# DeltaNet's last head: output weights and turned output in places of their own, and two products of the head in front kept for the turn

## The chip, the cores and the metric

The kernel runs on one core of one Trainium2 chip. The metric is the device time of the whole program in microseconds (us), median of several runs, lower is better. All tensors are float32. The core has a matrix engine (TensorE, in the rows PE, with its weight loads as PEld), a vector engine (DVE), a scalar engine (ACT), a general engine (POOL) and an engine that mostly issues transfers (SP). Each engine runs its own instructions strictly in order; semaphores tie them together. ACT, SP and POOL can issue DMA transfers, which then run beside everything else (ACTq and SPq in the rows). Sums of TensorE are made in eight banks (`ps[0]` to `ps[7]`, "bank" in the rows).

## The reference

Two layers of an encoder over 512 rows of 1024 numbers. Layer 0 mixes the rows with a bidirectional gated DeltaNet, layer 1 with latent attention; behind each mixer stand a residual sum with a layer norm, a mixture of 16 experts, and another residual sum with a norm. The change touches the end of the DeltaNet mixer:

```python
o = _rmsnorm_f32(o, norm_w) * jax.nn.silu(z)          # per head, 128 wide
y = o.reshape(bsz, seqlen, DN_V_DIM) @ w_out          # 16 value heads x 128 -> 1024
x = _layernorm(DEEPNORM_ALPHA * x + y, ln1_g[i], ln1_b[i])
y = _grouped_moe(x, router_w, router_bias, w_gate[i], w_up[i], w_down[i])
```

`z` is one more projection of the input (`x @ w_in`), `w_out` is 2048 x 1024, and the product with it is summed head by head into the residual rows. The mixture picks 2 of 16 experts for each row, so it can begin only when all residual rows, with the last head in them, have gone through the norm and the router.

## The kernel before, in words

`delta_net` goes over eight key heads (0 to 7), each with two value heads. A head's `body(i, uses)` on TensorE is, in order: `make_z` (the z projection, 32 instructions of `128x256`, line 610, from the weights `wz`); three levels of `make_x`, `make_v` and `make_y`, which turn solved 16x16 blocks into the whole triangular inverse (lines 648, 663, 655); four steps of the recurrence in both directions (lines 698, 699, 716, 724, 728); and `turn_o`, which transposes the gated output `zs` (line 737). While a recurrence step runs, TensorE also takes pieces of the product of the head in front with its output weights, eight pieces y0 to y7 for a head (`make_y_of`, `project_out`, line 576, four instructions of `128x512` each in the trace): `between_steps` gives two slots in each step. The list `of_step` leaves two slots empty, and then y6 and y7 are made before `turn_o`. Which head has which list is in `dn_uses` and `body`: heads 1 to 5 (MAIN) and head 7 (LAST) fill all eight slots, head 6 (NEXT_TO_LAST) fills six and makes y6 and y7 between its last step and its turn.

Head 7 has no head behind it that could carry its own product. Behind its turn it makes eight pieces "end0" to "end7" with nothing in between, and from end3 on the transposes of finished residual rows (line 1607) and the router's products (lines 1623, 1628) stand between them. Just before its turn TensorE makes a sum of router weights (line 752, `128x64`).

Buffers: the turned output of a head is `oT`, the output weights of a head are `wo` = `t["wd"][:, 2]`, loaded in two halves by ACT (`load_output`, lines 946), each half when the additions of the head in front have read past it. ACT's `take_o` (line 956) copies the turned output from its bank into `oT` once the product that read the old one is done. The z weights of head i+1 are loaded by ACT (`load_z`, line 950) behind the second square of head i's output. Expert weights have four seats (`wgu`, the gate and up halves of 1 MB each, and `wd`, 1 MB). DeltaNet uses these seats as scratch: `ring[2]`, seat 2 of `wgu`, holds `th`, `later`, `dec` and `kqm`. SP fills the seats with experts 0 to 3 as DeltaNet lets go of them: expert 0's gate and up at the convolution of head 7, then 1, then 2 (line 478), last 3 (line 484). The first pass of the mixture needs experts 0 and 1, the second 1 and 2, the third 2 and 3 (96 places an expert, 128 rows a pass).

The solved blocks reach TensorE through memory: SP stores `A` (`take_blocks`, line 414), reads it back in rows (line 417), POOL solves them (`solve`), SP stores the result (line 422), and when POOL has cleared `forms`, SP and ACT place it there in 64-byte pieces (`place_blocks`, line 378).

Order within an engine is the order of the code; there is no scheduler.

Of the kernel before, what the change touches and what calls it, by code (L numbers as in the profile page):

```python
# [12 lines left out]
P = 128  # L13
D = 1024
# [113 lines left out]
def dn_uses(following, projecting, earlier):  # L128

    last = not following  # L130
    names = list(GATES)
    for l in range(BASE, LEVELS):
        names += [(f"X{l}{h}", 4 + h) for h in range(2)]
        for h in range(2):
            names.append((f"V{l}{h}", 2 + h))
        if l < LEVELS - 1:
            names += [(f"Y{l}{h}", 6 + h) for h in range(2)]
    if following:
        names += SCORES + PREPARE
    if earlier:  # L140
        names += OUTPUT if projecting or last else OUTPUT[:6]
    for s in range(4):
        for d in range(2):
            if s:
                names.append((f"kq{s}{d}", 4 + d))
            names += [(f"w{s}{d}", 2 + d), (f"os{s}{d}", 6 + d)]
    if following and not projecting:
        names += OUTPUT_END
    names += TURN_O
    if projecting:  # L150
        names += PROJECT
    if last:
        names += [(f"end{n}", n % 2) for n in range(8)]
    return Uses(names)
# [21 lines left out]
def delta_net(nc, t, dram):  # L176
# [10 lines left out]
    with ExitStack() as ctx:  # L187
# [16 lines left out]
        wo = t["wd"][:, 2]  # L204
        tapr = sb("tapr", [P, 2, P])
# [37 lines left out]
        o_in = [sem(f"o_in{n}") for n in range(2)]  # L243
# [137 lines left out]
        def _(sp):  # L381
# [86 lines left out]
            load_gate_up(sp, t, dram, 0, 0)  # L468
            take_blocks(NK - 1)
# [7 lines left out]
            sp.wait_ge(qkd_ready, NK * 4)  # L477
            load_gate_up(sp, t, dram, 0, 2)
# [6 lines left out]
            load_down(sp, t, dram, 0, 3)  # L485

        @block.tensor
        def _(pe):
# [78 lines left out]
            def project_out(uses, name, i, head, n, h):  # L567
                tt, half = (n // 2, n % 2) if name == "end" else (n % TT, n // TT)
                if n == 0 and h == 0:
                    pe.wait_ge(o_in[0], (head + 1) * 16)  # L570
                    pe.wait_ge(oT_ready, 1 + head * 2 + 2)
                if n == (1 if name == "end" else 4) and h == 0:
                    pe.wait_ge(o_in[1], (head + 1) * 16)
                if h == 0:
                    begin(uses, f"{name}{n}", i)
                mm = pe.matmul(ps[uses.at[f"{name}{n}"][0]][:], oT[:, h, tt], wo[:, h, half * 512:(half + 1) * 512], start=h == 0, stop=h == 1)  # L576
                if h:
                    done(mm, uses, f"{name}{n}")
# [20 lines left out]
            def body(i, uses):  # L599
# [84 lines left out]
                if not earlier:  # L684
                    between_steps = [(lambda s=s: make_z(s, (0, KD - 2 if s < 3 else KD)), lambda s=s: make_z(s, (KD - 2, KD)) if s < 3 else None) for s in range(4)]
                elif projecting or not following:
                    between_steps = [(lambda s=s: make_y_of(2 * s), lambda s=s: make_y_of(2 * s + 1)) for s in range(4)]
                else:
                    of_step = ((0, 1), (2, None), (3, 4), (5, None))
                    between_steps = [tuple((lambda n=n: make_y_of(n)) if n is not None else (lambda: None) for n in both) for both in of_step]  # L690
# [59 lines left out]
                else:  # L750
                    for k in range(KD):
                        mm = pe.matmul(ps[3][:, 0:4 * NE], ones, wba[:, k], start=k == 0, stop=k == KD - 1)
                    mm.then_inc(weights_summed, 1)
                    turn_o()
                    for n in range(8):
                        for h in range(2):
                            project_out(uses, "end", i, i, n, h)
                        if n in (3, 5, 7):
                            rows.turn(pe, n // 2 - 1)
                        if n == 7:  # L760
                            rows.route_sum(pe, 0)
                        if n in (5, 7):
                            rows.route_parts(pe, n // 2 - 2)
# [23 lines left out]
        def _(act):  # L787
# [99 lines left out]
            def body(i, uses):  # L887
# [7 lines left out]

                if earlier:
                    if following:
                        act_silu(i + 1, 3)
                    z_tanh(0)
                for l in range(BASE, LEVELS):  # L900
# [14 lines left out]
                    if earlier and l == BASE + 1:  # L915
                        z_tanh(1)
                if following:
# [30 lines left out]
                def load_z(n):  # L948
                    off = Z_OFF + n * 2 * P
                    act.dma_start(wz[:], w_dram[:, :, off:off + 2 * P] if isinstance(n, int) else w_dram[:, :, bass.ds(off, 2 * P)]).then_inc(z_in, 16)  # L950

                def take_o():
                    for h in range(2):
                        bank = got(uses, f"oT{h}", i)
                        act.wait_ge(y_ready, 1 + i * 8)
                        act.mul(oT[:, h].rearrange("p t n -> p (t n)"), bank[:], nw[:, 0:1]).then_inc(oT_ready, 1)

                load_output(0)
                square_o(1)
                if following:  # L960
                    load_z(i + 1)
                    take_gates(i + 1)
                    move_keys(i + 1)
                if projecting or not following:
# [179 lines left out]
        def _(dve):  # L1144
# [162 lines left out]
            def body(i, uses):  # L1307
# [107 lines left out]
                add_first, add_then = ((0, 2, 3, 5), (1, None, 4, None)) if following and not projecting else ((0, 2, 4, 6), (1, 3, 5, 7))  # L1415
# [64 lines left out]
                if following and not projecting:  # L1480
# [1571 lines left out]
```

## Time and profile before

| what | value |
|---|---|
| median of 3 runs | 1397.2 us (1396.18 to 1398.2) |
| span of the profiled execution, first to last instruction | 1397.5 us |
| TensorE busy | 1324.2 us, 95% of the span |
| DVE busy | 790.1 us, 57% |
| ACT, POOL busy | 350.8 us, 303.4 us |
| mean granted TensorE clock | 0.978 |

The profile is of one execution, whose own time is given as its span alone; it lies inside the runs' own spread. A row of the timeline has the start and the length in us, the engine, the line, the operation, what it wrote and read, the number of merged instructions and, in brackets, how long the engine had been idle before and what ended that. A matmul's length holds the tail of its pipeline, so the distance from one start to the next is the better price. In a window, PEclk is the granted share of TensorE's full clock of 2.4 GHz: 1.00 is 2.4 GHz, 0.50 is 1.2 GHz.

### The profile page before, as it was taken

The page shows a single profiled execution, that of the slowest core. Times are in us where ns is not written, and L with a number is a line of the kernel's source. Part 1 is how long each engine was busy: PE and PEld are TensorE (multiplying, and loading weights), DVE is VectorE, ACT ScalarE, POOL GpSimd, SP SyncE. Part 2 cuts the span into 40 slices and gives each one's busy share as a digit, 9 for nine tenths or more (in the row PEclk, how much of TensorE's full clock was granted, in tenths as well). Part 3 has the DMA queues.
Part 4 walks back from the last instruction along what each step waited for, and adds up shares of the span by engine and source line. Part 5 has one row for each costly group of instructions (what it writes and reads, how often), then busy time and mean ns, then how long its engine had stood idle before and what let it go on. Part 6 is the DMA issues. An engine that isn't in the chain of part 4 may idle for free. (4 is left out here: it accounts for less than half of the span.)

```text
span 1397.5 us, 22511 instructions
## 1 busy us (share of the span) xinstructions
PE 1324.2 (95%) x8070; PEld 760.1 (54%) x8070; DVE 790.1 (57%) x1733; ACT 350.8 (25%) x785; POOL 303.4 (22%) x536
## 2 busy tenths in 40 slices
PE   8979999999999999999988999999999999899995
PEld 5448575765757657576756333345445454533332
DVE  2856667676676767666557343274344455644227
ACT  3322322223222222323212222113332222222210
POOL 2254416044250432505002000131000000200025
PEclk9989999999999999999989999999999999899998
DMA  6440414306042160522732999860211119299973
GB/s 211 127 108 14 113 53 131 91 28 176 28 144 78 44 183 6 151 67 76 246 121 76 353 409 412 328 229 1 74 42 43 41 50 369 109 356 413 413 296 116
DMA packets 173479, 220.97 MB, mean 158 GB/s; under 512 B 57376, under 2 KB 107936, under 8 KB 173408
## 3 DMA queue, kind: packets, MB, share of 16 engines
q1 hardware_dynamic: 134464, 166.05, 34.4%
q10 hardware_dynamic: 33856, 35.92, 7.6%
q0 software_dynamic: 5088, 18.02, 3.6%
q8 instruction: 47, 0.77, 0.2%
q14 instruction: 24, 0.20, 0.0%
HBM read 185.63 MB, written 34.34 MB: 157 GB/s over the span
## 5 line engine op out<-in xcount | busy, mean ns | idle before, releaser
L528 PE MATMUL bank<-xT,wgu 128*128 128x512 f32 x448 | 196.5, 597 | 2.7 <-DVE wgu L1226 2.7
L2083 PE MATMUL bank<-wgu,moe_xgT 128*32 128x512 f32 x1536 | 169.8, 594 | 1.0 <-issue 0.7
L528 PEld LDWEIGHTS bank<-xT,wgu 128*128 128x128 f32 x448 | 84.5, 191 | 104.5 <-issue 104.5
L1226 DVE SCALAR_TENSOR_TENSOR wgu<-bank,taps,wgu 128x510 f32<-128x510 f32 (+1 forms) x128 | 95.6, 747 | 65.5 <-ACT wgu L825 59.8
L576 PE MATMUL bank<-wd,oT 128*128 128x512 f32 x256 | 123.6, 609 | 2.4 <-DMA wd<-dn_w_out 1.4
L610 PE MATMUL bank<-wd,xT 128*128 128x256 f32 x512 | 120.7, 386 | 1.6 <-DMA wd<-dn_w_in 1.6
L2083 PEld LDWEIGHTS bank<-wgu,moe_xgT 128*32 128x32 f32 x1536 | 49.1, 110 | 103.5 <-issue 92.0
L610 PEld LDWEIGHTS bank<-wd,xT 128*128 128x128 f32 x512 | 95.8, 192 | 17.3 <-issue 2.9
L2118 PE MATMUL bank<-wd,moe_hidT 128*32 128x512 f32 x768 | 87.0, 593 | 2.4 <-DVE moe_hidT L2368 1.2
L2364 DVE TENSOR_TENSOR moe_hid<-moe_silu,bank 128x256 f32<-128x256 f32 x24 | 10.1, 421 | 126.1 <-ACT moe_silu L2207 126.1
L1679 POOL DMA_INDIRECT wgu<-slots_y,fetch x8 | 11.3, 1416 | 274.4 <-DMA slots_y<-moe_y_rows 260.4
L576 PEld LDWEIGHTS bank<-wd,oT 128*128 128x128 f32 x256 | 46.9, 195 | 40.3 <-issue 36.2
L2935 DVE TENSOR_REDUCE mla_mx<-bank 128x1 f32<-128x512 f32 x32 | 21.9, 686 | 74.4 <-PE bank L2702 74.4
L934 ACT ACTIVATE vs<-bank,gb 128x128 f32<-128x128 f32 x96 | 30.6, 377 | 125.2 <-PE bank L716 125.2
L2118 PEld LDWEIGHTS bank<-wd,moe_hidT 128*32 128x32 f32 x768 | 25.4, 110 | 56.7 <-issue 56.4
L171 POOL TENSOR_TENSOR mla_row_rstd<-mla_row_mv,masks 128x1 f32<-128x1 f32 x8 | 1.5, 190 | 235.0 <-DVE mla_row_mv L1567 235.0
L2201 ACT ACTIVATE moe_xgT<-bank,gain_cols 128x128 f32<-128x128 f32 x104 | 39.2, 457 | 46.9 <-PE bank L2133 32.6
L2919 DVE SCALAR_TENSOR_TENSOR res<-bank,mla_inv,res 128x512 f32<-128x512 f32 x64 | 45.8, 747 | 8.1 <-PE bank L2755 5.6
L1324 DVE TENSOR_TENSOR res<-res,bank 128x512 f32<-128x512 f32 x64 | 43.1, 675 | 12.2 <-PE bank L576 12.0
L2731 PE MATMUL bank<-mla_wo,late 128*128 128x512 f32 x112 | 49.9, 599 | 0.0
L1093 POOL TENSOR_TENSOR wd<-wgu 128x512 f32<-128x512 f32 x32 | 46.7, 1490 | 0.0
L825 ACT ACTIVATE wgu<-bank,taps 128x512 f32<-128x512 f32 x28 | 19.3, 688 | 107.9 <-PE bank L528 107.9
(356 smaller groups left out, 2277.0 us busy)
## 6 DMA issues: line engine op xcount, KB each, us to landing
wgu<-moe_w_gate SPq DMA_DIRECT2D x32, 1024.0 KB, 12.8
wgu<-moe_w_up SPq DMA_DIRECT2D x32, 1024.0 KB, 14.6
wd<-moe_w_down SPq DMA_DIRECT2D x32, 1024.0 KB, 15.2
wgu<-dn_w_in SPq DMA_DIRECT2D x32, 512.0 KB, 4.1
slots_x<-gains SPq DMA_DIRECT2D x5, 1920.0 KB, 10.3
wd<-dn_w_out ACTq DMA_DIRECT2D x16, 512.0 KB, 4.1
xT<-slots_x ACTq DMA_DIRECT2D x16, 512.0 KB, 8.0
wgu<-gate_rows SPq DMA_DIRECT2D x14, 512.0 KB, 5.0
```

The lines of the kernel that those rows point to most:

```text
L528: mm = pe.matmul(bank[:], wqkv[:, ct, k], xT[:, k], start=k == 0, stop=k == KD - 1)
L576: mm = pe.matmul(ps[uses.at[f"{name}{n}"][0]][:], oT[:, h, tt], wo[:, h, half * 512:(half + 1) * 512], start=h == 0, stop=h == 1)
L610: mm = pe.matmul(bank[:, (n % 2) * 256:(n % 2) * 256 + 256], xT[:, k, tt * P:(tt + 1) * P], wz[:, k], start=k == 0, stop=k == KD - 1)
L934: ins = act.mul(vs[:, d, h], bank[:, h * P:(h + 1) * P], gb[:, COEF * TT + tt, d, h:h + 1])
L1093: nc.gpsimd.tensor_tensor(qkd[:, 2 * d + h], dec[:, h], kqm[:, d], ALU.mult).then_inc(qkd_ready, 1)
L1226: ins = nc.vector.scalar_tensor_tensor(out=conv[:, ct, lo:hi], in0=bank[:, lo + d:hi + d], scalar=w[:, j:j + 1], in1=conv[:, ct, lo:hi], o ...
L1324: nc.vector.tensor_tensor(y, y, bank[:], ALU.add).then_inc(y_ready, 1)
L2083: mm = pe.matmul(ps[2][seats].rearrange("p (a f) -> p a f", a=2), xgT[:, j % ROW_BUFS, k, seats], wgu[:, e % RING, :, k], start=k == 0, st ...
L2118: mm = pe.matmul(result_bank(j, half)[seats], hidT[:, j % 2, f, seats], wd[:, e % RING, f, half * 512:(half + 1) * 512], start=f == 0, sto ...
L2201: act.activation(xgT[:, j % ROW_BUFS, k], ps[half][:, k % 4 * P:(k % 4 + 1) * P], ACT.Identity, bias=shift_k[k], scale=gain_k[k]).then_inc ...
L2731: done(pe.matmul(begin(f"y{n}")[:], oT[:, tt * P:(tt + 1) * P], wo[:, half * 512:(half + 1) * 512], start=True, stop=True), f"y{n}")
L2919: nc.vector.scalar_tensor_tensor(out=y, in0=ps[b][:], scalar=inv[:, n // 2:n // 2 + 1], in1=y, op0=ALU.mult, op1=ALU.add).then_inc(y_ready, 1)
```

## The change

1. Head 7 gets output weights of its own, `wo_last`, in the first 2048 columns of `ring[2]` (where `th` and `later` were). SP loads all 1 MB in one transfer as soon as head 7's convolution is through (`silu_ready`). ACT's two `load_output` of head 7 go.
2. Expert 2's gate and up (2 MB in two transfers, SP) can no longer be loaded early into this seat; they move from behind the norm rows to the end of DeltaNet's SP program, behind the last addition into the residual rows.
3. ACT copies head 7's turned output into `kqT` instead of `oT`, and so waits no longer for the product of head 6.
4. Head 7 gets head 6's list of slots: pieces y6 and y7 of head 6's product leave the steps. y6 is made between the router's weight sum and the turn, y7 between the turn and end0. DVE adds them behind its scaling of the output. They get banks 4 and 5.
5. Head 6 loads the z weights of head 7 behind `z_tanh(1)` (as soon as its own z products are read) and not behind the second square.

```diff
@@ dn_uses
     if earlier:
-        names += OUTPUT if projecting or last else OUTPUT[:6]
+        names += OUTPUT if projecting else OUTPUT[:6]
@@
-    if following and not projecting:
+    if not projecting:
         names += OUTPUT_END
@@
         wo = t["wd"][:, 2]
+        wo_last = ring[2][:, 0:2 * D].rearrange("p (h n) -> p h n", h=2)
@@ SP
             load_gate_up(sp, t, dram, 0, 0)
+            sp.wait_ge(silu_ready, NK * 4)
+            sp.dma_start(wo_last, wo_dram[:, 2 * NK - 2:2 * NK]).then_inc(o_last_in, 16)
             take_blocks(NK - 1)
@@
-            sp.wait_ge(qkd_ready, NK * 4)
-            load_gate_up(sp, t, dram, 0, 2)
@@
             load_down(sp, t, dram, 0, 3)
+            sp.wait_ge(y_ready, 1 + NK * 8)
+            load_gate_up(sp, t, dram, 0, 2)
@@ TensorE, project_out
+                rows_T, weights_o = (kqT, wo_last) if name == "end" else (oT, wo)
                 if n == 0 and h == 0:
-                    pe.wait_ge(o_in[0], (head + 1) * 16)
+                    if name == "end":
+                        pe.wait_ge(o_last_in, 16)
+                    else:
+                        pe.wait_ge(o_in[0], (head + 1) * 16)
                     pe.wait_ge(oT_ready, 1 + head * 2 + 2)
-                if n == (1 if name == "end" else 4) and h == 0:
+                if name == "y" and n == 4 and h == 0:
                     pe.wait_ge(o_in[1], (head + 1) * 16)
@@ TensorE, body
-                elif projecting or not following:
+                elif projecting:
@@
                     mm.then_inc(weights_summed, 1)
+                    make_y_of(6)
                     turn_o()
+                    make_y_of(7)
@@ ACT, body
                     if earlier and l == BASE + 1:
                         z_tanh(1)
+                        if following and not projecting:
+                            load_z(i + 1)
@@ ACT, take_o and what stands around it
-                        act.wait_ge(y_ready, 1 + i * 8)
-                        act.mul(oT[:, h].rearrange("p t n -> p (t n)"), bank[:], nw[:, 0:1]).then_inc(oT_ready, 1)
-
-                load_output(0)
+                        if following:
+                            act.wait_ge(y_ready, 1 + i * 8)
+                        turned = oT if following else kqT
+                        act.mul(turned[:, h].rearrange("p t n -> p (t n)"), bank[:], nw[:, 0:1]).then_inc(oT_ready, 1)
+
+                if following:
+                    load_output(0)
                 square_o(1)
                 if following:
-                    load_z(i + 1)
+                    if projecting:
+                        load_z(i + 1)
@@
-                if projecting or not following:
+                if projecting:
                     load_output(1)
@@ DVE
-                add_first, add_then = ((0, 2, 3, 5), (1, None, 4, None)) if following and not projecting else ((0, 2, 4, 6), (1, 3, 5, 7))
+                add_first, add_then = ((0, 2, 4, 6), (1, 3, 5, 7)) if projecting else ((0, 2, 3, 5), (1, None, 4, None))
@@
                 scale_o()
-                if following and not projecting:
+                if not projecting:
                     add_output("y", 6)
                     add_output("y", 7)
```

TensorE at the end of head 7, from its last recurrence step on. The first rows are of the kernel before (L576 is a product piece, two of these to a piece; L716 and L728 are the recurrence, L752 the router's weight sum, L737 the turn, L1607 the transposes of the residual rows):

```order
L576 MATMUL bank<-wd,oT 128x512 x2
L716 MATMUL bank<-r,wgu 128x128 x4
L576 MATMUL bank<-wd,oT 128x512 x2
L728 MATMUL bank<-vn,wd 128x128 x4
L752 MATMUL bank<-wba,masks 128x64 x8
L737 MATMUL bank<-masks,late 128x128 x8
L576 MATMUL bank<-wd,oT 128x512 x8
L1607 MATMUL bank<-masks,res 128x128 x8
```

And now, with line numbers some lines higher (L583 is the product piece):

```order
L583 MATMUL bank<-wd,oT 128x512 x2
L723 MATMUL bank<-r,wgu 128x128 x4
L735 MATMUL bank<-vn,wd 128x128 x4
L759 MATMUL bank<-wba,masks 128x64 x8
L583 MATMUL bank<-wd,oT 128x512 x2
L744 MATMUL bank<-masks,late 128x128 x8
L583 MATMUL bank<-wd,oT 128x512 x2
L583 MATMUL bank<-wgu,kqT 128x512 x8
L1622 MATMUL bank<-masks,res 128x128 x8
```

One piece left this step (another left step 1 in the same way), one stands before the turn and one behind it, and the end pieces read `wgu` and `kqT`.

SP's transfers from the norm rows to the end of DeltaNet and the start of the mixture, before:

```order
L1548 DMA gains<-ln_b 128x1024
L1888 DMA wgu<-moe_w_gate 128x4x512
L1889 DMA wgu<-moe_w_up 128x4x512
L1894 DMA wd<-moe_w_down 128x2x1024 x2
L1888 DMA wgu<-moe_w_gate 128x4x512
L1889 DMA wgu<-moe_w_up 128x4x512
L1894 DMA wd<-moe_w_down 128x2x1024
L187 UNCONDITIONAL_BRANCH
L1982 UNCONDITIONAL_BRANCH
L1894 DMA wd<-moe_w_down 128x2x1024
L1988 DMA xT<-slots_x 128x1024 x3
```

And now:

```order
L1563 DMA gains<-ln_b 128x1024
L1909 DMA wd<-moe_w_down 128x2x1024 x2
L1903 DMA wgu<-moe_w_gate 128x4x512
L1904 DMA wgu<-moe_w_up 128x4x512
L1909 DMA wd<-moe_w_down 128x2x1024
L1903 DMA wgu<-moe_w_gate 128x4x512
L1904 DMA wgu<-moe_w_up 128x4x512
L187 UNCONDITIONAL_BRANCH
L1997 UNCONDITIONAL_BRANCH
L1909 DMA wd<-moe_w_down 128x2x1024
```

Expert 2's pair of transfers moved past two down loads and expert 3's pair.

ACT in head 6, from its second tanh of z (`late<-bank`) to the squares of the keys of head 7, before:

```order
L894 ACTIVATE late<-bank 128x512
L911 COPY sq<-bank 64x4x64 x8
L894 ACTIVATE late<-bank 128x512
L856 ACTIVATE wd<-bank 128x512
L858 COPY gains<-bank 128x512
```

And now:

```order
L903 ACTIVATE late<-bank 128x512
L924 COPY sq<-bank 64x4x64 x8
L903 ACTIVATE late<-bank 128x512
L907 DMA wd<-dn_w_in 128x8x256
L865 ACTIVATE wd<-bank 128x512
L867 COPY gains<-bank 128x512
```

The load of z weights (1 MB) now stands here, ahead of head 6's recurrence.

## Rows read from the trace of the kernel before

**Rows 1.** Timeline of TensorE, and one row of DVE, where head 7 begins.
```profile
657.98 1.28 DVE L1324 TENSOR_TENSOR res<-res,bank 128x512 f32<-128x512 f32 x2
658.71 0.40 PE L630 MATMUL bank<-masks,tapr 32*128 32x32 f32 x2
660.73 8.86 PE L610 MATMUL bank<-wd,xT 128*128 128x256 f32 x32 [1.62 <-DMA wd<-dn_w_in]
669.52 1.15 PE L648 MATMUL bank<-wgu,wd 64*64 64x64 f32 x32
```
**Rows 2.** Timeline of TensorE, the same products of z in head 6.
```profile
598.90 7.07 PE L610 MATMUL bank<-wd,xT 128*128 128x256 f32 x32
```
**Rows 3.** Timeline of ACT and of the queues: z's tanh in head 6, loads.
```profile
619.82 0.60 ACT L894 ACTIVATE late<-bank 128x512 f32<-128x512 f32 x1 [3.48 <-PE bank L610]
654.24 0.40 ACTq L950 DMA_DIRECT2D wd<-dn_w_in  x1
661.14 1.90 SPq L378 DMA_DIRECT2D wgu<-T_rows  x4
```
**Rows 4.** Windows: length, busy us by engine, PEclk, DMA share, GB/s.
```profile
663.00:664.00 1.00, 1.00 (x4) 0.81 (x3) 0.00 (x0) 0.00 (x0) 1.00 (x2) 0.50 1.19 112
665.00:666.00 1.00, 1.00 (x7) 0.87 (x6) 0.00 (x0) 0.00 (x0) 0.97 (x1) 1.00 0.99 277
```
**Rows 5.** Timeline of TensorE, recurrence of head 6 from step 1 to y6.
```profile
633.35 0.60 PE L698 MATMUL bank<-St,kqT 128*128 128x256 f32 x2
...
638.21 0.67 PE L724 MATMUL bank<-vs,keys 128*128 128x256 f32 x2 [0.36 <-ACT vs L934]
...
653.57 2.74 PE L576 MATMUL bank<-wd,oT 128*128 128x512 f32 x6
```
**Rows 6.** Timeline of TensorE, recurrence of head 7 from step 1 on.
```profile
691.89 0.60 PE L698 MATMUL bank<-St,kqT 128*128 128x256 f32 x2
...
693.62 1.88 PE L576 MATMUL bank<-wd,oT 128*128 128x512 f32 x4
695.34 1.05 PE L716 MATMUL bank<-r,wgu 128*128 128x128 f32 x8
```
**Rows 7.** Timeline of TensorE, end of head 7 to the first residual rows' transposes.
```profile
714.66 1.90 PE L752 MATMUL bank<-wba,masks 128*128 128x64 f32 x16
718.01 0.63 PE L737 MATMUL bank<-masks,late 128*128 128x128 f32 x4 [1.46 <-DVE late L1474]
...
720.66 3.75 PE L576 MATMUL bank<-wd,oT 128*128 128x512 f32 x4 [1.09 <-issue]
725.77 7.25 PE L576 MATMUL bank<-wd,oT 128*128 128x512 f32 x12 [1.36 <-DMA wd<-dn_w_out]
732.85 1.04 PE L1607 MATMUL bank<-masks,res 128*128 128x128 f32 x8
```
**Rows 8.** Windows over the end pieces, columns as in rows 4.
```profile
720.00:725.00 5.00, 3.75 (x4) 1.17 (x4) 0.48 (x1) 0.56 (x1) 0.00 (x0) 0.50 1.03 385
725.00:730.00 5.00, 4.23 (x6) 1.93 (x7) 0.62 (x2) 0.00 (x0) 0.00 (x0) 0.55 0.37 148
```
**Rows 9.** Timeline of DVE, POOL and ACT around the scaling and the turn.
```profile
657.38 0.69 DVE L1474 SCALAR_TENSOR_TENSOR late<-late,rs 128x512 f32<-128x512 f32 x1 [1.18 <-POOL rs L1046]
655.67 0.58 POOL L1044 TENSOR_TENSOR rs<-ss,o_eps 128x4 f32<-128x4 f32 x1 [1.34 <-DVE ss L1413]
716.75 0.20 POOL L1044 TENSOR_TENSOR rs<-ss,o_eps 128x4 f32<-128x4 f32 x1 [2.77 <-DVE ss L1413]
719.29 1.27 ACT L956 ACTIVATE oT<-bank,nw 128x512 f32<-128x512 f32 x2 [3.35 <-PE bank L737]
```
**Rows 10.** Timeline: last addition, second pass of experts; landing of gate weights.
```profile
742.44 0.69 DVE L1324 TENSOR_TENSOR res<-res,bank 128x512 f32<-128x512 f32 x1 [1.03 <-PE bank L576]
782.38 7.07 PE L2083 MATMUL bank<-wgu,moe_xgT 128*32 128x512 f32 x64 [0.16 <-ACT moe_xgT L2201]
DMA to landing us min/median/max: 5.1/12.5/16.2
```

More of the change, by code:

```diff
@@ L242, in delta_net @@
         z_in, taps_in = sem("z_in"), sem("taps_in")
-        o_in = [sem(f"o_in{n}") for n in range(2)]
+        o_in, o_last_in = [sem(f"o_in{n}") for n in range(2)], sem("o_last_in")
         link, alink = sem("dve_link"), sem("act_link")
@@ L575, in project_out @@
                     begin(uses, f"{name}{n}", i)
-                mm = pe.matmul(ps[uses.at[f"{name}{n}"][0]][:], oT[:, h, tt], wo[:, h, half * 512:(half + 1) * 512], start=h == 0, stop=h == 1)
+                mm = pe.matmul(ps[uses.at[f"{name}{n}"][0]][:], rows_T[:, h, tt], weights_o[:, h, half * 512:(half + 1) * 512], start=h == 0, stop=h == 1)
                 if h:
@@ L894, in z_tanh, with load_z @@
                     act.activation(zt[:, n], bank[:], ACT.Tanh, scale=0.5).then_inc(zt_ready, 1)
+                def load_z(n):
+                    off = Z_OFF + n * 2 * P
+                    act.dma_start(wz[:], w_dram[:, :, off:off + 2 * P] if isinstance(n, int) else w_dram[:, :, bass.ds(off, 2 * P)]).then_inc(z_in, 16)
                 if earlier:
@@ L946, in load_output @@
                     act.dma_start(wo[:, :, half * 512:(half + 1) * 512], wo_dram[:, at, half * 512:(half + 1) * 512]).then_inc(o_in[half], 16)
-                def load_z(n):
-                    off = Z_OFF + n * 2 * P
-                    act.dma_start(wz[:], w_dram[:, :, off:off + 2 * P] if isinstance(n, int) else w_dram[:, :, bass.ds(off, 2 * P)]).then_inc(z_in, 16)
                 def take_o():
```

## The prediction

> **What bounds the kernel now.** I read the engines' shares first: TensorE is busy 95% of the span, so an edit pays where it takes a wait off TensorE or lets its clock stay up, and almost nowhere else. Then I read the timeline of TensorE over heads 6 and 7, since nothing else changes, and the windows for the clock. Two places stand out.
>
> First, where head 7 begins. TensorE is done at 659.11 (658.71 + 0.40) and starts the z products at 660.73, having waited 1.62 us for their weights, which ACT issued at 654.24 [rows 1, 3]. The 32 products then take until 669.52, that is 8.79 us, against 7.07 in head 6 [rows 1, 2]. The reason is in the windows: the granted clock was 0.50 at 663 and 1.00 again at 665 [rows 4]. It fell just after the wait.
>
> Second, behind head 7's recurrence. From the router's weight sum at 714.66 to the first transpose of residual rows at 732.85 are 18.19 us [rows 7]. In them TensorE waits 1.46 us for the scaled output, 1.09 for ACT's copy of the turned output (the row calls it issue), and 1.36 for the second half of the output weights. The clock is 0.50 from 720 to 725 and 0.55 to 730 [rows 8]: end0 alone takes 3.75 us, where a piece in the recurrence takes 1.72 (695.34 - 693.62) [rows 6]. Behind 732.85 the clock is back, and DVE waits 1.03 us for TensorE's last piece [rows 10]; so TensorE, not DVE, sets the pace to the router, and the router sets when the mixture starts.
>
> **The change part by part.**
>
> *z weights earlier.* They are issued behind the second tanh of z in head 6, which ends at 620.42 [rows 3]. A load took 6.49 us from issue to first use (660.73 - 654.24), so they land near 627, 32 us before use: the wait goes. What is late next is the bank: DVE's additions of y6 and y7, which read it, end at 659.26 [rows 1], so z starts at 659.3 and ends, at full clock, at 666.4. Next come the solved blocks. SP issues its four placings from 661.14 to 663.04 [rows 3]; small pieces show as a DMA share of 1.19 at only 112 GB/s at 663, and in 665 to 666 the rate is up at 277 GB/s [rows 4], so the last of them left about 665.5. With about 1 us to land and signal (my estimate) TensorE could start at 666.8 instead of 669.52: **2.7 us**. Bounds: 3.4 if the blocks are there first (1.62 + 8.79 - 7.07); 0 if they truly land only at 669.5; and below nothing, to -1, if the z load, still under way until 627 while TensorE nears head 6's recurrence (it is in step 1 at 633.35 [rows 5]), holds up the small copies of A that SP makes in that time, and through them DVE, which has a step of their preparation in the middle of the recurrence. I take the 2.7, since the blocks' own row is the nearest.
>
> *Two slots emptied.* Head 6 has exactly the new list, so it is the measure: from step 1 to y6 it took 20.22 us (653.57 - 633.35), with a wait of 0.36 for ACT laid bare [rows 5]; head 7 took 22.77 from step 1 to its weight sum (714.66 - 691.89) [rows 6, 7]. So the weight sum starts 2.55 us earlier, at 712.11, although two pieces (3.44) left: 0.9 us of ACT's and DVE's latency comes bare. Bounds for this: 2.2 to 3.4.
>
> *The turn.* Weight sum 1.90, y6 1.72: TensorE is at the turn at 715.7. The second scaled pair is what comes last. In head 6 it was ready at 658.07 (657.38 + 0.69), 4.50 us behind the start of y6 [rows 5, 9]; that puts it at 716.6 here. So some 0.4 us of waiting is left of the 1.46. The second half of the transposes ends about 717.2, y7 fills 1.72, and ACT's two copies (1.27 together, most of the first under the transposes) [rows 9] are hidden under it: end0 starts at **718.9** instead of 720.66.
>
> POOL's first operation there took 0.58 us in head 6, beside DVE's scaling, and 0.20 in head 7, where DVE was adding from a bank [rows 9]. With the additions moved behind the scaling, head 7 becomes like head 6, and I took the 4.50 of head 6, which has this in it; the other value would make it 4.1. The Trainium skill, "SBUF — State Buffer", on the shared port pair, says that a DVE instruction with two inputs in SBUF contends with a GpSimd instruction that reads SBUF, and the second to issue blocks. By that rule the 0.38 us is certain here, the trace's two lengths agree, and the sum stays.
>
> *End pieces.* Their weights are now one transfer of SP, released near the z products of head 6 (598.90) [rows 2], over 100 us before their use at 718.9, so the wait of 1.36 goes. Are they at full clock? In the new order TensorE's idle time from 712.1 to 718.9 is about 0.4 us, against 1.46 + 1.09 and more before the clock fell. I take full clock: end0 to end3 take 4 x 1.73 = 6.9, and the transposes start at 725.8. Against 732.85: **7.0 us** in this part, the 2.55 included. Bounds: 7.5 (the pair ready at 4.1, no bare latency); and if the clock is as low as before over all four pieces, 3.75 - 1.73 plus 7.25 - 5.2, that is 4.1 less: 2.9.
>
> *From there to the router* all is as before but earlier. DVE adds y6 and y7 (0.69 each) before end0 is done, in the time in which it idled. *Fewer or moved transfers* cost nothing on TensorE: ACT's two issues go, and SP issues one more where it is then idle until head 7's scores are made. *Expert 2's weights*: below.
>
> Sum: 2.7 + 7.0 = 9.7 us. The profiled span of 1397.5 would become 1387.8; it stood 0.3 above the median of the runs, so I take 1397.2 - 9.7 = **1387.5 us**.
>
> **The rivals.**
>
> *The clock falls anyway (20%).* The weight sum is narrow work (128x64), transposes are short, and a wait of 0.4 is left; what the clock reacts to is visible only as what went before it fell (here waits of 1.6 and of 1.46 and 1.09). Then one stretch of low clock costs 1.7 us and a repetition of the old one 4.1: 1389.2 to 1391.6. For it: head 7's weight sum exists nowhere else at full clock for long. Against: the X and V phases of every head are made of 64-wide products and run at 1.00.
>
> *The z part gives nothing (11%).* The solved blocks decide at 669.5, since the row there shows no idle time in TensorE that would tell when they landed. Then the result is 7.0 less than before: 1390.2.
>
> *Slower (4%).* Expert 2's 2 MB are issued behind the last addition, 743.1 in old time [rows 10], some 733.4 in the new, instead of about 80 us earlier. The second pass needs them at 782.38, 39 us later. Gate loads landed after 16.2 us at the worst, in the thick of the mixture's traffic [rows 10]. A queue behind the scattering of rows would have to hold them 39 us before TensorE waits at all, and 49 before the gain is gone; at 55 us the result would be 1403.
>
> *Nothing comes through (4%).* The router's end would be earlier but the mixture would start when some other thing is ready, or give it back to its weight stream. Against it: the loads of experts 4 and later are issued by TensorE's progress, and so shift with it. 1397.
>
> **How the numbers follow.** The forecast has 61%; with the two smaller gains, 92% for faster by over 0.2% (2.8 us, about what a measurement of this kernel can tell from no change), 4% within, 4% slower. The low end is both bounds at their best, 3.4 + 7.5 = 10.9, and 1.7 for one stretch of low clock that may fall on other work once everything is shifted: 1397.2 - 12.6 = 1384.6. The high end holds the two smaller-gain rivals: 1391.8.
>
> **What the changed profile would show.** Step by step: z products of head 7 with no wait for weights and about 7.1 us long; then a short wait, under 1 us, before the first 64x64 products; head 7 from step 1 to the weight sum in about 20.2 us; y6, transposes with some 0.4 us idle, y7; end0 to end3 as one run of 16 instructions of about 6.9 us, with no wait for dn_w_out and PEclk 1.00; weight sum to first transposes of residual rows 13.7 us instead of 18.19; the second pass of the mixture with no wait for wgu. I would be wrong if the clock is at 0.50 behind the turn, if the first 64x64 products start less than 2 us earlier against head 6's end, or if TensorE waits in the mixture for a moe_w_gate or moe_w_up load.

## The result, and the profile after

| | before | changed |
|---|---|---|
| median, runs of the first comparison | 1397.7 us (4 runs, 1396.18 to 1400.97) | 1387.8 us (4 runs, 1387.04 to 1393.33) |
| ratio to before, 95% interval | | 0.9929 [0.9906, 0.9952] |
| the same kernel again, more runs | 1398.2 us (12 runs) | 1387.6 us (6 runs), 0.9921 [0.9903, 0.9940] |
| span of the profiled execution | 1397.5 us | 1391.5 us; in the repeat 1385.3 us |

The forecast was 1387.5 us. The interval of the first ratio means 7 to 13 us less.

The first profiled execution of the changed kernel was the slowest of its four (1393.33 us; a run's time is 1.8 us more than its span), and a reader who subtracts spans would find 6 us. The windows tell why. They show 0 to 40 us, first of the changed kernel as first profiled, then of its repeat (length, busy us of PE, PEld, DVE, ACT and POOL, PEclk, DMA share, GB/s):

```profile
0.00:40.00 40.00, 33.67 (x141) 23.90 (x142) 7.92 (x18) 11.21 (x21) 7.58 (x15) 0.83 0.57 182
```
```profile
0.00:40.00 40.00, 34.01 (x156) 21.96 (x157) 11.59 (x23) 16.30 (x27) 8.85 (x17) 1.00 0.70 223
```

In the one execution the granted clock was low at the very beginning (0.83 on the mean of 40 us, against 1.00), more than 500 us before anything that was changed, and head 6's z products start at 603.85 instead of 598.35. So I count from the start of head 6's z products, the last row in front of the change that all traces have [rows 2].

Timeline of TensorE in the changed kernel, head 6's z products in the part that one query gave, and the start of head 7:

```profile
603.85 4.48 PE L617 MATMUL bank<-wd,xT 128*128 128x256 f32 x20
...
664.35 7.14 PE L617 MATMUL bank<-wd,xT 128*128 128x256 f32 x32 [0.30 <-DVE res L1339]
671.66 1.15 PE L655 MATMUL bank<-wgu,wd 64*64 64x64 f32 x32 [0.17 <-issue]
```

Against [rows 1]: the wait for dn_w_in is gone, what ends last in front of the z products is DVE's addition, as said, and they take 7.1 us. In front of the first 64x64 products TensorE stands still for 0.17 us; the row calls it issue, so what of it is the solved blocks isn't shown. Counted from head 6's z products the first 64x64 products come after 67.81 us (671.66 - 603.85) instead of 70.62 (669.52 - 598.90): 2.8 us.

The same timeline over the end of head 7:

```profile
695.76 1.88 PE L583 MATMUL bank<-wd,oT 128*128 128x512 f32 x4
697.47 1.05 PE L723 MATMUL bank<-r,wgu 128*128 128x128 f32 x8
698.89 0.67 PE L731 MATMUL bank<-vs,keys 128*128 128x256 f32 x2 [0.36 <-ACT vs L949]
...
714.25 1.90 PE L759 MATMUL bank<-wba,masks 128*128 128x64 f32 x16
715.99 1.94 PE L583 MATMUL bank<-wd,oT 128*128 128x512 f32 x4
717.76 0.60 PE L744 MATMUL bank<-masks,late 128*128 128x128 f32 x4
718.80 0.66 PE L744 MATMUL bank<-masks,late 128*128 128x128 f32 x4 [0.44 <-DVE late L1489]
719.29 1.88 PE L583 MATMUL bank<-wd,oT 128*128 128x512 f32 x4
721.01 7.03 PE L583 MATMUL bank<-wgu,kqT 128*128 128x512 f32 x16
727.87 1.04 PE L1622 MATMUL bank<-masks,res 128*128 128x128 f32 x8
```

Against [rows 6, 7]: step 1 has the bare wait of 0.36 us that head 6 has; y6 (715.99) and y7 (719.29) stand around the turn; of its waits 0.44 us is left; the four end pieces are one run of 16 instructions. From weight sum to the transposes of residual rows are 13.62 us, where there were 18.19. The windows over the end pieces:

```profile
720.00:725.00 5.00, 5.00 (x13) 2.21 (x12) 2.23 (x6) 0.54 (x1) 0.00 (x0) 1.00 0.91 361
725.00:730.00 5.00, 5.00 (x19) 2.60 (x18) 4.46 (x9) 1.07 (x2) 0.74 (x2) 1.00 0.01 3
```

Both are at 1.00 [rows 8 had 0.50 and 0.55]. The DMA share of 0.91 in the first is expert 3's load, and end0 to end3 take 6.86 us beside it (727.87 - 721.01), as forecast.

At the router, whose first DVE row is `gate_exp<-bank`, the changed kernel is 138.37 us behind head 6's z products (742.22), the repeat 138.27 (736.62), the kernel before 148.30 (747.20): 9.9 to 10.0 us. The 9.93 of the first profile are the three parts: 2.81 at the start of head 7, 2.55 in its recurrence (22.77 to 20.22), 4.57 behind the weight sum (18.19 to 13.62).

```profile
742.22 0.22 DVE L1671 TENSOR_TENSOR gate_exp<-bank,row_rstd 128x64 f32<-128x64 f32 x1 [0.20 <-PE bank L1643]
```

Expert 2's weights, the place of the slower rival: issued at 738.17, landed 5.4 and 8.5 us later, used at 776.81 without a wait for them.

```profile
738.17 0.37 SPq L1903 DMA_DIRECT2D wgu<-moe_w_gate  x1
738.59 0.52 SPq L1904 DMA_DIRECT2D wgu<-moe_w_up  x1
```
```profile
776.81 7.07 PE L2098 MATMUL bank<-wgu,moe_xgT 128*32 128x512 f32 x64 [0.16 <-ACT moe_xgT L2216]
```

### The profile page after: what moved, and what is told of

It reads as the page before. It is cut to its first block and busy times, and to the rows that moved or that the text cites. A ratio compares the mean times of both kernels' runs of the same rounds, so it can differ in the third digit from the quotient of the medians.

```text
span 1391.5 us, 22509 instructions
## 1 busy us (share of the span) xinstructions
PE 1320.9 (95%) x8070; PEld 760.0 (55%) x8070; DVE 790.1 (57%) x1733; ACT 350.4 (25%) x785; POOL 303.1 (22%) x536
## 5 line engine op out<-in xcount | busy, mean ns | idle before, releaser
L583 PE MATMUL bank<-wd,oT 128*128 128x512 f32 x224 | 105.3, 593 | 0.0
L583 PEld LDWEIGHTS bank<-wd,oT 128*128 128x128 f32 x224 | 39.9, 191 | 28.4 <-issue 27.3
```

What stands on the lines that cost most here:

```text
L583: mm = pe.matmul(ps[uses.at[f"{name}{n}"][0]][:], rows_T[:, h, tt], weights_o[:, h, half * 512:(half + 1) * 512], start=h == 0, stop=h == 1)
```

## The experiments

Nine variants were run, and the changed kernel once more. "Blocks" is the start of head 7's first 64x64 products and "router" the first `gate_exp` row of DVE, both counted from the start of head 6's z products; "end" is the distance from weight sum to the transposes of residual rows. All from one profiled execution each; the ratio is of the timed runs.

| kernel | blocks | end | router | gain at router | ratio to before [95%] |
|---|---|---|---|---|---|
| before | 70.62 | 18.19 | 148.30 | | |
| z_early | 67.96 | 19.18 | 146.61 | 1.7 | 0.9970 [0.9957, 0.9984] |
| own_places | 70.61 | 15.63 | 145.74 | 2.6 | 0.9987 [0.9977, 0.9998] |
| own_filled | 71.14 | 12.95 | 143.57 | 4.7 | 0.9970 [0.9955, 0.9985] |
| own_and_z | 67.79 | 15.5 | 142.81 | 5.5 | 0.9961 [0.9944, 0.9978] |
| z_late | 70.81 | 13.61 | 141.38 | 6.9 | 0.9954 [0.9941, 0.9967] |
| hold_one | 67.80 | 15.32 | 141.17 | 7.1 | 0.9937 [0.9912, 0.9961] |
| both_before | 67.80 | 14.38 | 139.12 | 9.2 | 0.9928 [0.9904, 0.9952] |
| changed, again | 67.71 | 13.62 | 138.27 | 10.0 | 0.9921 [0.9903, 0.9940] |
| weights_late | 67.58 | 13.61 | 138.14 | 10.2 | 0.9931 [0.9913, 0.9950] |
| expert2_late | 67.58 | 13.62 | 138.14 | 10.2 | 1.0019 [1.0007, 1.0032] |

The trace tells steps of a few tenths of a us apart, the ratios only steps of 2 us. Behind the router the profiled executions scatter: from there to the last instruction it is 650.3 us before, 649.3 and 648.7 in the two of the changed kernel, and 646.8 to 649.5 in the experiments apart from expert2_late.

### z_early: only the z weights earlier

```diff
@@ ACT, behind z_tanh(1)
+                        if following and not projecting:
+                            load_z(i + 1)
@@ ACT, behind square_o(1)
                 if following:
-                    load_z(i + 1)
+                    if projecting:
+                        load_z(i + 1)
```

> The kernel before with only the z weights of head 7 loaded early (edit 5). Theory: head 7's z products take 7.1 us without a wait, and its first 64x64 products start 2.8 us earlier counted from head 6's z products; the end of head 7 is as before (18.2 us from weight sum to residual transposes); median 1395 us, 2.8 under the kernel before. Rival (solved blocks decide, z is worth nothing): the first 64x64 products start as before, the wait moves in front of them, no change in time.

Timeline of TensorE, both places:

```profile
658.24 7.14 PE L610 MATMUL bank<-wd,xT 128*128 128x256 f32 x32 [0.30 <-DVE res L1327]
665.69 1.15 PE L648 MATMUL bank<-wgu,wd 64*64 64x64 f32 x32 [0.31 <-issue]
...
716.82 3.75 PE L576 MATMUL bank<-wd,oT 128*128 128x512 f32 x4 [1.18 <-issue]
723.18 6.98 PE L576 MATMUL bank<-wd,oT 128*128 128x512 f32 x12 [2.61 <-DMA wd<-dn_w_out]
730.00 1.04 PE L1610 MATMUL bank<-masks,res 128*128 128x128 f32 x8
```

The start of head 7 did as expected, 2.7 us, so the rival (blocks decide) is out. But the end was not as before: the wait for the second half of the output weights grew from 1.36 to 2.61 us, and only 1.7 us of the 2.7 reached the router. That half took 9.7 us to land here, 8.4 in the kernel before, and the difference is the growth of the wait. ACT issues it behind expert 3's three transfers: at 713.46, with SP's from 711.47 on. In the kernel before it is 717.30 and 715.31, the same distance, so the early z load does not explain the slower landing; each is one execution, and the cause is open. The timed ratio says 2 to 6 us, more than the 1.7 of the trace, whose execution took 1394.72 us where the median of twelve is 1392.93. It can't tell 2.8 from 4, and the loss at the end rests on this one profile.

### z_late: everything but the z weights

```diff
-                        if following and not projecting:
-                            load_z(i + 1)
...
-                    if projecting:
-                        load_z(i + 1)
+                    load_z(i + 1)
```

> The changed kernel with the z weights loaded late, as before (edits 1 to 4 without 5). Theory: 1.6 us of wait and about 1.7 us of low clock at the start of head 7 are back, the end of head 7 keeps 13.6 us; median about 1390.6, 7 under the kernel before. Rival (the parts are worth something only together, since only one clock window is lost): about 1388, as the changed kernel.

```profile
661.48 8.86 PE L617 MATMUL bank<-wd,xT 128*128 128x256 f32 x32 [1.82 <-DMA wd<-dn_w_in]
670.27 1.15 PE L655 MATMUL bank<-wgu,wd 64*64 64x64 f32 x32
```

As expected: 1389.5 us, 6.9 us at the router. The wait at head 7's start is back at 1.82 us, with 8.79 us of z products, and the end keeps its 13.61. Put onto this kernel, the early z load is worth 3.0 to 3.1 us at the router. So this rest of the change does not need the z part; what the z part alone is worth is 1.7 us by z_early's profile and 2 to 6 by its times.

### own_places: places of their own, all pieces in the steps

```diff
@@ against the changed kernel, TensorE
-                elif projecting:
+                elif projecting or not following:
...
-                    make_y_of(6)
                     turn_o()
-                    make_y_of(7)
...
```

Not shown of the edit: the bank names, DVE's order of additions and the z load, all three as in the kernel before.

> The kernel before with only weights and turned output of the last head in places of their own (edits 1 to 3): all eight pieces stay in the steps, z weights late. Theory (the waits are what lets the clock fall): 1.46 us wait before the turn and about 0.9 us behind it stay, the clock falls to half as before, end0 to end3 come in about 11 us with the wait of 1.36 us for weights gone; 16.6 to 17 us from weight sum to residual transposes, median 1396. Rival (the wait for weights in the middle kept the clock low): the clock comes back within one window, 15 us, median 1394.5.

```profile
714.52 1.90 PE L759 MATMUL bank<-wba,masks 128*128 128x64 f32 x16
717.88 0.63 PE L744 MATMUL bank<-masks,late 128*128 128x128 f32 x4 [1.46 <-DVE late L1484]
718.67 0.73 PE L744 MATMUL bank<-masks,late 128*128 128x128 f32 x4 [0.17 <-DVE late L1484]
720.52 9.80 PE L583 MATMUL bank<-wgu,kqT 128*128 128x512 f32 x16 [1.11 <-issue]
730.15 1.04 PE L1617 MATMUL bank<-masks,res 128*128 128x128 f32 x8
```

Windows of the same kernel over the end pieces:

```profile
720.00:725.00 5.00, 4.48 (x6) 1.93 (x7) 0.62 (x1) 0.42 (x1) 0.00 (x0) 0.50 0.97 385
725.00:730.00 5.00, 5.00 (x12) 2.20 (x11) 2.99 (x7) 0.00 (x0) 0.67 (x2) 0.91 0.02 4
```

The waits before and behind the turn are the old ones and the clock fell as before, 0.50 from 720 to 725, but it was back sooner: 0.91 on the mean of 725 to 730 instead of 0.55. So the end took 15.63 us, between what theory and rival said. The wait for the weights in the middle of the end pieces cost 2.56 us in the kernel before, 1.36 as a wait and 1.2 as clock. My theory had only the first. The median, 1394.5 us, is the rival's.

### own_filled: the waits filled with products that nobody reads

```diff
+                    pe.wait_ge(oq_ready, i * 6 + 6)
+                    for _ in range(2):
+                        pe.matmul(ps[4][:], ident, c[:, 0:512], start=True, stop=True)
                     turn_o()
+                    pe.matmul(ps[4][:], ident, c[:, 0:512], start=True, stop=True)
```

The lines stand on own_places and are all that differs from it.

> As own_places, and TensorE makes products that nobody reads where it waited: two of 128x512 (1.7 us) before the turn and one (0.9 us) behind it. It computes nothing that is used. Theory: the clock stays at 1.00, end0 to end3 take 6.9 us, although the turn and end0 start no earlier; about 13.1 us from weight sum to residual transposes, 3.5 to 4 us less than own_places; median 1392. Rival (narrow products of 64 columns and transposes let the clock fall, not the waits): the clock is at 0.50 over end0 to end3 as in own_places, and the time is the same or 0.2 us more.

```profile
715.38 1.90 PE L759 MATMUL bank<-wba,masks 128*128 128x64 f32 x16
717.12 1.94 PE L763 MATMUL bank<-masks 128*128 128x512 f32 x4
718.89 1.31 PE L744 MATMUL bank<-masks,late 128*128 128x128 f32 x8
720.04 1.02 PE L765 MATMUL bank<-masks 128*128 128x512 f32 x2
721.38 7.11 PE L583 MATMUL bank<-wgu,kqT 128*128 128x512 f32 x16 [0.32 <-issue]
```

Windows of the same kernel:

```profile
720.00:725.00 5.00, 4.68 (x13) 1.97 (x12) 0.69 (x1) 1.27 (x2) 0.00 (x0) 1.00 1.05 415
```

This is the clock alone. The same narrow weight sum and the same transposes stand there, end0 starts exactly as far behind the weight sum as in own_places (6.00 us), and the clock stayed at 1.00. Products without a purpose took 2.7 us off the end. Its 12.95 us are what I expected (13.1); the step from own_places is smaller than the 3.5 to 4 us said, since own_places had come out better than its theory. The rival, that narrow work lets the clock fall, is out; what decides here is whether TensorE stands still between.

### both_before and hold_one: how much waiting is too much

```diff
@@ both_before                                @@ hold_one
                     make_y_of(6)
+                    make_y_of(7)             -                    make_y_of(6)
                     turn_o()                                      turn_o()
-                    make_y_of(7)                                  make_y_of(7)
```

In hold_one y6 is back in step 3; the lists of slots, banks and additions that go with it are not shown.

> The changed kernel with y6 and y7 both in front of the turn, as head 6 has them, and none behind it. Theory: the 0.4 us of wait before the turn goes, about 1.1 us of wait for ACT's copy come back between the turn and end0, which starts 0.7 us later; the clock stays at 1.00 since the one wait is short; 14.2 to 14.4 us from weight sum to residual transposes, median 0.7 us over the changed kernel. Rival (any bare wait behind the narrow work lets the clock fall): a stretch at 0.50 over the end pieces, 16 us or more, median 2.5 us over.

> The changed kernel with only y7 held, behind the turn; y6 is back in step 3 of the recurrence. Theory: the wait before the turn is 1.7 to 2.2 us, none behind it; with one wait of that length before the end pieces the clock falls for one or two stretches, as it did behind the 1.6 us wait at the start of head 7 in the kernel before: y7 and the end pieces take 10 us instead of 8.7; median 2 to 3 us over the changed kernel. Rival (it takes both waits, before and behind the turn): the clock stays up and only the wait costs, 1 us over.

TensorE in both_before, then in hold_one with its window:

```profile
714.14 1.04 PE L744 MATMUL bank<-masks,late 128*128 128x128 f32 x8
716.36 7.11 PE L583 MATMUL bank<-wgu,kqT 128*128 128x512 f32 x16 [1.19 <-issue]
```
```profile
712.62 0.63 PE L744 MATMUL bank<-masks,late 128*128 128x128 f32 x4 [0.87 <-DVE late L1488]
714.39 0.72 PE L744 MATMUL bank<-masks,late 128*128 128x128 f32 x4 [1.15 <-DVE late L1488]
714.91 3.55 PE L583 MATMUL bank<-wd,oT 128*128 128x512 f32 x4
```
```profile
714.00:718.00 4.00, 3.61 (x8) 1.87 (x9) 0.34 (x1) 1.26 (x2) 0.00 (x0) 0.61 1.05 409
```

both_before came out as expected: one wait of 1.19 us, the clock up, 0.8 us later at the router. So y7's place behind the turn is worth 0.8 us and y6's before it more: hold_one has 2.0 us of waits, in two pieces close together and not in the one that I expected, a stretch of low clock behind them (y7 took 3.55 us instead of 1.88), and is 2.8 to 2.9 us late at the router. Of these, 1.7 us are behind the weight sum (15.32 against 13.62); 1.1 are in the recurrence, where y6 is work again (43.71 us from the first 64x64 products to the weight sum, against 42.59 in the changed kernel's repeat). Hold_one's rival, that two separate waits are needed, is not out, since it got two.

Around the turn the clock fell behind 1.46 + 0.17 + 1.11 us of standing still and behind 0.87 + 1.15, and stayed up behind a single 1.19 and behind 0.44. The wait of 1.62 us at head 7's start, which I took for the one piece to compare with, is not alone either; in the kernel before, 2 us ahead of it, stands this one:

```profile
658.12 0.66 PE L737 MATMUL bank<-masks,late 128*128 128x128 f32 x4 [0.52 <-DVE late L1474]
```

So there the clock fell behind 0.52 + 1.62; with 0.51 + 0.30 in the changed kernel it stayed up. No single wait of these places is shown to be enough, and one of 1.19 us was not.

### weights_late: the last head's weights loaded at the end of the recurrence

```diff
             sp.wait_ge(o_step, 1 + NK * 8)
+            sp.dma_start(wo_last, wo_dram[:, 2 * NK - 2:2 * NK]).then_inc(o_last_in, 16)
             load_gate_up(sp, t, dram, 0, 3)
```

> The changed kernel with the last head's output weights loaded late: SP issues the 1 MB at the end of the recurrence, in front of expert 3's transfers, about 5 us before end0 could start. Theory: the load lands 5 to 6.5 us after its issue, so end0 waits 1 to 2 us, and that wait may cost a stretch of low clock (1.7 us) too; 15 to 17 us from weight sum to residual transposes, median 1.5 to 3.5 us over the changed kernel. Rival (the early load is worth nothing, the 1.36 us wait of the kernel before came from the load's second half alone): no wait, 13.6 us, the same median.

```profile
712.51 1.88 PE L582 MATMUL bank<-wd,oT 128*128 128x512 f32 x4
714.23 7.03 PE L582 MATMUL bank<-wgu,kqT 128*128 128x512 f32 x16
```
```profile
708.13 0.37 SPq L483 DMA_DIRECT2D wgu<-dn_w_out  x1
708.54 0.47 SPq L1902 DMA_DIRECT2D wgu<-moe_w_gate  x1
```

My expectation failed and the rival held: the 1 MB landed 4.8 us behind its issue, 1.3 us before end0, and nothing waited. In the kernel before, half of that size took 8.4 us. The most likely difference is the place in the traffic: issued in front of expert 3's 3 MB it landed in 4.8 us; issued on ACT's queue, 1 to 2 us behind SP's three transfers of them, it took 8.4 us, presumably since it shared the DMA engines with them. I did not try the two queues apart from the order, so this cause is not shown. What is shown is that the load of the changed kernel need not be early: in front of expert 3's it is early enough.

### expert2_late: the slower rival driven to its point

```diff
-            sp.wait_ge(y_ready, 1 + NK * 8)
-            load_gate_up(sp, t, dram, 0, 2)
@@ mixture, SP, behind the three row fetches
+            if layer == 0:
+                load_gate_up(sp, t, dram, layer, 2)
```

> The changed kernel with expert 2's gate and up (2 MB) loaded later still: in the mixture, behind the scattered rows have been fetched (about 29 us later than now). This is the slower rival of the prediction driven to where it should decide. Theory: the load is issued about 774 and lands 6 to 12 us later, among the row fetches; the mixture's second pass, which otherwise starts at 776.8, waits 4 to 8 us, with a stretch of low clock behind it; median 5 to 9 us over the changed kernel, that is, nearly all of the gain gone. Rival (the pass has slack elsewhere): under 1 us over.

```profile
770.60 1.23 PE L2084 MATMUL bank<-masks,xT 128*128 128x128 f32 x8 [0.95 <-DMA xT<-slots_x]
782.19 8.12 PE L2098 MATMUL bank<-wgu,moe_xgT 128*32 128x512 f32 x60 [10.36 <-DMA wgu<-moe_w_up]
```

Issued at 768.80, the second half landed 13.3 us later; the second pass waited 10.4 us, and the clock was 0.74 on the mean of 780 to 790. The whole gain is gone and a little more. The wait is longer than the 4 to 8 us that I expected. The next experts' loads (770.48 on) are on the same queue behind it and may have held it up; I did not test that. The mechanism of the rival is real; in the changed kernel it has some 30 us of room.

### own_and_z: without the held pieces

The change without edit 4, its diff being that of own_places on the changed kernel without the z load.

> Places of their own for the last head and z weights early, with all eight pieces in the steps (edits 1, 2, 3 and 5, without 4). Theory (the z part alone lost about 1 us of its gain because the second half of the output weights landed no earlier, and places of their own free it): the first 64x64 products 2.7 us earlier, and behind the turn as own_places, 15.6 us from weight sum to residual transposes; about 5.3 us earlier at the router than the kernel before, median 1392. Rival (the z part's loss lay in the clock, whose low stretches begin at fixed times): the end takes 17 us or more again, 4 us at the router.

5.5 us at the router, where z_early and own_places alone add to 4.3. The missing 1.2 us are the longer wait for the output weights in z_early's one profile (2.61 us for 1.36), which this kernel doesn't have; its end, 15.5 us, is that of own_places, so the rival with 17 us is out. The held pieces bring the other 4.5 us.

### The changed kernel again

> The changed kernel once more, beside own_and_z on the same chip, for a narrower ratio. It should come to 0.9925 to 0.9945 of the kernel before; its profile should show 13.6 us from weight sum to residual transposes and the router 9.9 us earlier, counted from head 6's z products, and a span near 1386 where the first 40 us are not at low clock.

It came to 0.9921, a little under the 0.9925 to 0.9945 that I expected, with the end at 13.62 us, the router 10.0 us earlier and a span of 1385.3; its figures are in the two tables.

## Why the prediction was right

*z weights earlier: 2.7 said, 2.8 measured* in the changed kernel, and 3.0 to 3.1 against z_late, whose wait was a little longer than before. The order was right: bank first, then at most 0.17 us of standing still, where I had 0.4. (My own figures gave less: 665.5 and 1 us of landing are 666.5, not 666.8.) That the small pieces were out at 665.5, and the 1 us, no run shows by itself; the runs show that the blocks were there in time. In weights_late, whose placings are issued as in the others, TensorE takes them without a wait 67.58 us behind head 6's z products, which is 666.5 in the time of the kernel before.

*Two slots emptied: 2.55 said.* From step 1 to weight sum it is 20.22 us in the changed kernel (714.25 - 694.03), the very figure of head 6 [rows 5].

*The turn and the end pieces: 13.7 said, 13.62 measured.* Wait before the turn 0.44 for 0.4; end0 6.76 us behind the weight sum for 6.8. POOL's first operation took 0.58 us again, now in head 7:

```profile
716.35 0.58 POOL L1059 TENSOR_TENSOR rs<-ss,o_eps 128x4 f32<-128x4 f32 x1 [1.37 <-DVE ss L1428]
```

It stood beside DVE's scaling (716.19 to 716.87) and ended 0.06 us behind it; before, it took 0.20 beside an addition from a bank [rows 9]. The Trainium skill, "SBUF — State Buffer", on the shared port pair, has it so: a DVE instruction with two inputs in SBUF, as the scaling is, and a GpSimd instruction that reads SBUF exclude each other. The trace agrees.

*Where the parts were priced unevenly.* I booked the wait for the output weights as the 1.36 us of its row and the low clock as one thing of 4.1 us. own_places showed that this wait cost another 1.2 us by a clock that stayed low longer, and z_early that its length is not fixed (2.61 us in that profile). In the sum this changed nothing, as the changed kernel removes all of it; as a forecast for a part it was 1.2 us short. I had also let the early load of these weights carry the 1.36; weights_late showed that a load 5 us ahead, in front of expert 3's transfers, does it as well.

*The clock rival (20%)* named as what came before the fall a wait of 1.6 us and waits of 1.46 and 1.09; the first had 0.52 in front of it, the second 0.18 between. It had one true piece: with 2.0 us of waiting around the turn instead of 0.44 the clock falls, as hold_one shows, and the low stretch costs 1.7 us, its price in the forecast. With 1.19 us it stays up (both_before).

*Where the sum and the runs differ.* 9.7 us were forecast, 9.9 to 10.0 stand at the router, and the medians differ by 9.9 and 10.6. From the router to the end the changed kernel's profiles are 1.0 and 1.6 us shorter than the one of before. Part of it is in the clock: from 450 to 500 us behind the router it is 0.93 before and 0.97 in both profiles of the changed kernel. But it is 0.93 too in z_late, own_filled, hold_one and weights_late, so it does not go with the change. The profile of before is also of a longer execution than the median: with 1.8 us over its span of 1397.5 its time comes to 1399.3, above all three runs known then (to 1398.2). The forecast compared that span with the median of times and found them 0.3 apart; since the 9.7 were taken off the median, nothing followed from it. The rest of the difference is open.

## What to carry to other kernels

Price a wait of TensorE by what follows it: behind 2.0 to 2.7 us of standing still, in two or three pieces close together, a stretch of work ran at half clock and cost 1.7 to 2.7 us on top of the waits. Keep one or two finished-but-not-urgent products back for the places where a chain over three other engines must run through (here the root and the scaling of the output in front of the turn, and ACT's copy behind it), and put one on each side of the turn. And when a load is late, look at what was issued in front of it before moving it far ahead: a megabyte landed in 4.8 us in front of 3 MB of expert weights, and half a megabyte, on another queue, took 8.4 us behind them.

## What the runs showed of the hardware

Three products that nobody reads, put into waits of 2.7 us in all, took 2.7 us off what followed (own_filled against own_places), at no delay of the products behind them. An engine kept busy for nothing was worth more than its idleness.

The same kernel can lose its clock in one execution and not in another: 0.83 instead of 1.00 on the mean of the first 40 us cost one profile 5.5 us (603.85 against 598.35), more than most of the effects measured here. The timeline of TensorE in this execution shows three short waits for ACT in front:

```profile
8.61 1.06 PE L515 MATMUL bank<-masks,res 128*128 128x128 f32 x8 [0.28 <-ACT xT L807]
10.01 1.06 PE L515 MATMUL bank<-masks,res 128*128 128x128 f32 x8 [0.33 <-ACT xT L807]
11.89 11.38 PE L522 MATMUL bank<-wba,xT 128*128 128x64 f32 x64 [0.82 <-ACT xT L807]
```

They are 1.43 us together. The eleven other profiles have one or two waits at this place, 0.77 to 1.12 us together, and all have the clock at 1.00 from 14 to 28 us. That the third wait is the cause is likely and was not tested. Distances within a trace, counted from a row in front of the change, are free of it.
